# One hybrid attention and state-space layer on 8 cores: one coefficient matrix for the own output, and a first stage with modulation products in column groups

**Trace summary.** The page is one execution under the profiler, slowest core; times in us unless marked ns, Lnnn a source line. Parts: engine busy times, 40 slices in busy tenths (PEclk is TensorE's granted clock), DMA queues, the critical chain, the costliest instruction groups (busy, mean ns, idle before and its releaser), DMA issues.

```text
span 1012.1 us, 13079 instructions; the slowest of 8 cores (997.8 to 1012.1 us)
## 1 busy us (share of the span) xinstructions
PE 906.4 (90%) x4988; PEld 742.1 (73%) x4988; DVE 677.1 (67%) x692; ACT 488.6 (48%) x799; POOL 410.0 (41%) x471
## 2 busy tenths in 40 slices
PE   5869989899899898998999989878899878979997
PEld 1258878687787786877878767567888767867886
DVE  1286976473772764828736558686777568999996
ACT  1343745142332441523414323667677658757874
POOL 0044316635646456455573564774435330000000
PEclk9979999999899999999998999999999999998999
DMA  8921312021121020211200202016433479999994
GB/s 280 290 78 32 104 42 85 21 63 42 42 68 36 23 84 21 64 41 42 84 21 21 84 0 106 2 63 211 157 133 105 127 219 300 328 350 315 330 337 168
DMA packets 34814, 124.45 MB, mean 123 GB/s; under 512 B 5440, under 2 KB 5568, under 8 KB 33472
## 3 DMA queue, kind: packets, MB, share of 16 engines
q1 hardware_dynamic: 32304, 119.61, 36.3%
q10 hardware_dynamic: 2448, 4.00, 1.4%
HBM read 123.07 MB, written 0.52 MB: 122 GB/s over the span
## 4 chain that ended last, share of the span: by engine, by line
PE 49%; DVE 22%; POOL 12%; issue 8%; DMA 5%; ACT 4%; POOLq 0%; SPq 0%; DVEq 0%; ACTq 0%
PE ps_ssd L587 18%; PE ps_e L1966 10%; DVE cv L1000 5%; DVE wt L111 4%; POOL srL L1153 3%; PE ps_ssd L655 3%; DMA late<-in_w_late 2%; POOL srH L1153 2%; DVE cv L998 2%; DMA wm<-in_w_mod 2%; PE ps_a L1424 2%; PE ps_norm L186 2%; PE ps_a L1381 2%; PE ps_a L1436 2%; PE ps_ssd L641 2%
## 5 line engine op out<-in xcount | busy, mean ns | idle before, releaser
L587 PE MATMUL ps_ssd<-hTH,wsH 128*128 128x512 f32 (+1 forms) x576 | 211.9, 368 | 0.0
L587 PE MATMUL ps_ssd<-hTL,wsH 128*128 128x512 f32 (+1 forms) x576 | 205.0, 356 | 0.0
L587 PE MATMUL ps_ssd<-hTH,wsL 128*128 128x512 f32 (+1 forms) x576 | 204.7, 355 | 0.0
L1000 DVE SCALAR_TENSOR_TENSOR cv<-pre,conv,cv 128x1280 f32<-128x1280 f32 x96 | 184.2, 1919 | 3.4
L998 DVE TENSOR_SCALAR cv<-pre,conv 128x1280 f32<-128x1280 f32 x24 | 65.5, 2728 | 172.1 <-POOL pre L1115 172.1
L111 POOL TENSOR_TENSOR wsL<-raw_s,wsH 128x1024 fp32r<-128x1024 f32 x41 | 107.3, 2626 | 44.4 <-ACT wsH L740 44.4
L587 PEld LDWEIGHTS ps_ssd<-hTH,wsL 128*128 128x128 f32 x576 | 109.5, 190 | 16.7 <-issue 1.7
L587 PEld LDWEIGHTS ps_ssd<-hTH,wsH 128*128 128x128 f32 x576 | 109.6, 190 | 16.6 <-issue 1.7
L587 PEld LDWEIGHTS ps_ssd<-hTL,wsH 128*128 128x128 f32 x576 | 109.2, 190 | 15.9
L769 ACT ACTIVATE cv<-cv 128x1280 f32<-128x1280 f32 x24 | 30.6, 1274 | 155.3 <-DVE cv L1000 155.3
L1133 POOL TENSOR_TENSOR xw<-tk,W 128x256 f32<-128x256 f32 x112 | 70.4, 658 | 51.0 <-PE ps_ssd L655 51.0
(11 more groups left out here) (281 smaller groups left out, 1887.1 us busy)
## 6 DMA issues: line engine op xcount, KB each, us to landing
tail_raw<-in_w_tail SPq DMA_DIRECT2D x58, 512.0 KB, 10.6
raw_more<-in_w_tail SPq DMA_DIRECT2D x48, 512.0 KB, 11.8
raw_s<-in_w_front SPq DMA_DIRECT2D x44, 512.0 KB, 3.6
late<-in_w_late SPq DMA_DIRECT2D x32, 512.0 KB, 4.0
wm<-in_w_mod SPq DMA_DIRECT2D x8, 1024.0 KB, 12.1
xt<-in_x SPq DMA_DIRECT2D x8, 512.0 KB, 12.3
wc<-in_w_c SPq DMA_DIRECT2D x8, 512.0 KB, 5.0
raw_more<-in_w_tail ACTq DMA_DIRECT2D x6, 512.0 KB, 6.1
```

Source lines behind the costliest of these rows:

```text
L587: ins = pe.matmul(o[:, 0:width], wp[a][:, kk], h[b][:, kk, tok:tok + width], start=kk == 0 and (a, b) == PARTS[0], stop=kk == KD - 1 and ( ...
L1000: ins = dve.scalar_tensor_tensor(out, tap_at(tap), cw[:, tap:tap + 1], out, ALU.mult, ALU.add)
```

**Old kernel.**

| what | us |
|---|---|
| median of the runs (2 runs, 1010.8 to 1012.23) | 1011.52 |
| the profiled execution's own time | 1013.88 |
| its span on the slowest core, core 5 | 1012.1 |
| spans of all cores | 997.8 to 1012.1 |
| PE busy | 906.4 (90%) |
| DVE, ACT, POOL busy | 677.1, 488.6, 410.0 |

**Computes.**

```python
mod_x = split(silu(c) @ w_mod + b_mod, 6);  mod_c = split(silu(c_ctx) @ w_mod + b_mod, 6)
hc = rmsnorm(ctx, norm1_g) * (1 + mod_c[1]) + mod_c[0]     # 256 context rows
hx = rmsnorm(x, norm1_g) * (1 + mod_x[1]) + mod_x[0]       # 1024 latent rows
proj = h @ w_in      # q and kv compressions, rope key, z, xs | B | C, dt, two gates
xs, bm, cm = split(silu(depthwise_conv(xbc)))              # 5 taps, over the rows
# state space, forwards and backwards, 8 groups of 4 heads, per direction:
a_cum = cumsum(dt * a)
y_diag[i] = sum_j (cm[i] . bm[j]) * exp(a_cum[i] - a_cum[j]) * dt[j] * xs[j]   # j <= i inside the chunk
y_off[i]  = exp(a_cum[i]) * cm[i] @ state_before_the_chunk
y = y_f + flip(y_b) + (d_skip[0] + d_skip[1]) * xs
# then attention of the latent rows, u = y * silu(z), group norm, gates, output projection, MLP
```

**Change tried.** It has two parts, which touch different engines and places.

**The own output.** The two directions share one coefficient matrix. POOL multiplies the two masks by `dt` of each direction and head and adds them (`mixed`, three instructions of 128x512, behind `masked` in its order). DVE multiplies the exponentials by that sum and then by the product of B and C, which it now only copies (128x128). `dtx` is replaced by a copy of the own rows (`xo`), and `own_y` is four matmuls instead of eight.

**The first stage.** All modulation weights but three are loaded behind the first two token tiles and ahead of the other eight; two front weights stand between. The four k-slices of a modulation product go to four groups of 32 output rows, and a matmul with a 0/1 matrix (`sel`, made by a reduction of the identity) adds the four when it turns them. Tiles are turned in pairs; ACT and DVE apply scale and shift while they copy from PSUM, four blocks of 128x256 each, so `modulate` is gone, and `hT` is a ring of two ranges. DVE takes all that is left of `hT`, POOL all that is left of the front weights. The turn of range r+1 stands inside the projection of range r.

```diff
-X_RING, WM_RING = 7, 3
+X_RING, WM_RING, H_RING = 5, 3, 2
 MB = 4
 MOD_HALVES = 2 * MB
-RMS_GROUPS = tuple((t, min(t + 2, NT)) for t in range(0, NT - 4, 2)) + tuple((t, t + 1) for t in range(NT - 4, NT))
-LOADS = ("w", "x", "w", "w", "x", "w", "x", "w", "x", "w", "x", "w", "x", "w") + ("x",) * (NT - 6)
-TURNS_AFTER = {2: (0, 2), 4: (2, 4), 6: (4, 6), 7: (6, 8)}
-TURNS_LATE = range(8, NT)
+QUAD = 32
 RANGES = tuple((t, t + 2) for t in range(0, NT, 2))
-LO_POOL = 3
+TURN_BANK = 4
+LOADS = ("w",) * WM_RING + ("x", "x") + ("w",) * (MOD_HALVES - WM_RING) + ("front", "front") + ("x",) * (NT - 2)
...
+                elif kind == "front":
+                    sp.dma_start(raw[:, n_front], io["w_front"][n_front]).then_inc(raw_in[n_front], 16)
+                    n_front += 1
...
-                        sp.wait_ge(turned, 2 * (t - X_RING) + 2)
+                        sp.wait_ge(turned, KD // 2 * ((t - X_RING) // 2 + 1))
...
-                    k_all = half * KD // 2 + kk
-                    mm = pe.matmul(ps[0:2, b % 2], act_c[:, k_all], wm[:, j % WM_RING, kk], start=k_all == 0, stop=k_all == KD - 1)
+                    mm = pe.matmul(ps[QUAD * kk:QUAD * (kk + 1), b % 2], act_w[:, half * KD // 2 + kk], wm[:, j % WM_RING, kk], start=half == 0, stop=half == 1)
...
+            def turn_pair(r):
+                pe.wait_ge(xn_ok, 2 * r + 2)
+                if r >= 1:
+                    pe.wait_ge(ev_a, r)
+                    pe.wait_ge(ev_v, r)
+                for kt in range(KD):
+                    for j, t in enumerate(range(*RANGES[r])):
+                        ins = pe.transpose(turned_part(kt)[:, j * P:(j + 1) * P], xt[:, t % X_RING, kt * P:(kt + 1) * P], ident)
+                    if kt % 2:
+                        ins.then_inc(turned, 1)
...
-                    ins = pe.transpose(ps[:, 2, 2 * j:2 * j + 2], mrow[0:2, b % 2, c * P:(c + 1) * P], ident[0:2, 0:2])
+                    ins = pe.matmul(ps[:, 2, 2 * j:2 * j + 2], mrow[:, b % 2, c * P:(c + 1) * P], sel[:], start=True, stop=True)
...
             for j in range(MOD_HALVES):
                 products(j)
-                if j == 1:
+                if j == 4:
                     pe.wait_ge(id_in, 16)
-                for t in range(*TURNS_AFTER.get(j, (0, 0))):
-                    turn_tile(t)
-                    if (j, t) == (MOD_HALVES - 1, 6):
-                        turn_rows(MB - 1)
+                    turn_pair(0)
                 if j >= 2 and j % 2 == 0:
                     turn_rows(j // 2 - 1)
-            n_.turn_tile = turn_tile
+            turn_rows(MB - 1)
+            n_.turn_pair = turn_pair
...
+        def evac_a(act, r):
+
+            act.wait_ge(mod_ok, 1)
+            if r >= H_RING:
+                act.wait_ge(lo_v, r - H_RING + 1)
+            s = which(r)
+            for bank in (0, 2):
+                act.wait_ge(turned, KD // 2 * r + bank + 1)
+                for kt in (2 * bank, 2 * bank + 1):
+                    ins = act.activation(hT[:, r % H_RING, kt], turned_part(kt), ACT.Identity, scale=modT[:, KD + kt, s:s + 1], bias=modT[:, kt, s:s + 1])
+            ins.then_inc(ev_a, 1)
...
+        def left(dve, r):
+            dve.wait_ge(hi_ok, r + 1)
+            split(dve, hL[:, :, columns(r)], hT[:, r % H_RING], hH[:, :, columns(r)]).then_inc(lo_v, 1)
...
-                norm.wait_rounded(pe, 0)
-                for a, b in SMALL_PARTS[:2]:
-                    pe.wait_ge(lo_ok if b else hi_ok, SMALL_ITEMS)
-                    for t in range(*RANGES[0]):
-                        small_part(t, a, b)
-                norm.wait_split(pe, 0)
-                for t in range(*RANGES[0]):
-                    small_part(t, *SMALL_PARTS[2]).then_inc(ring_mm, 1)
-                for t in TURNS_LATE:
-                    norm.turn_tile(t)
-                for r, tiles in enumerate(RANGES[1:], 1):
+                last = len(RANGES) - 1
+                for r, (t0, t1) in enumerate(RANGES):
+                    norm.wait_rounded(pe, r)
+                    if r == 0:
+                        pe.wait_ge(lo_ok, SMALL_ITEMS)
+                    for t in (t0, t1 - 1):
+                        ring(t)
+                        if r < last or t == t0:
+                            for a, b in SMALL_PARTS[:2]:
+                                small_part(t, a, b)
+                        if t == t0 and r < last:
+                            norm.turn_pair(r + 1)
                     norm.wait_split(pe, r)
-                    for t in range(*tiles):
-                        ring(t)
-
-                        for halves in (((0, 1),) if t < NT - 1 else ((0,), (1,))):
+                    if r < last:
+                        for t in (t0, t1 - 1):
+                            small_part(t, *SMALL_PARTS[2]).then_inc(ring_mm, 1)
+                    else:
+                        small_part(t0, *SMALL_PARTS[2]).then_inc(ring_mm, 1)
+                        for halves in ((0,), (1,)):
                             for a, b in SMALL_PARTS:
-                                ins = small_part(t, a, b, halves)
-                            if halves == (0,):
-                                ins.then_inc(first_used, 1)
-                        ins.then_inc(ring_mm, 1)
+                                ins = small_part(t1 - 1, a, b, halves)
+                            ins.then_inc(first_used if halves == (0,) else ring_mm, 1)
...
                 for r in range(R):
-                    for d in range(2):
-
-                        ins = pe.matmul(ps[:, 7, r * P:(r + 1) * P], EC[:, d, r * P:(r + 1) * P],
-                                        dtx[:, d, r // 2 * P:(r // 2 + 1) * P], start=d == 0, stop=d == 1)
+                    ins = pe.matmul(ps[:, 7, r * P:(r + 1) * P], EC[:, r * P:(r + 1) * P], xo[:, r // 2 * P:(r // 2 + 1) * P], start=True, stop=True)
...
-            act.wait_ge(norm.mod_mm, MOD_HALVES)
             hi(0)
             hi(1)
-            for n in range(3):
-                norm.rounded(act, n)
-            for t in TURNS_LATE:
-                norm.evac_a(t)
-            norm.rounded(act, 3)
-            hi(2)
-            norm.rounded(act, 4)
-            norm.own_columns(act)
+            norm.square(2)
+            norm.square(3)
+            for r in range(len(RANGES)):
+                norm.evac_a(act, r)
+                norm.rounded(act, r)
+                if r + 2 < len(RANGES):
+                    for t in range(*RANGES[r + 2]):
+                        norm.square(t)
+                if r == 2:
+                    hi(2)
             norm.wait_left(act)
...
-                dve.tensor_tensor(cbm[:], bcast(ps[:, 3, GC:GC + P].unsqueeze(1), 2, P), masks[:, UP:LOW + 1], ALU.mult).then_inc(cbm_ok, 1)
+                if g >= 1:
+                    dve.wait_ge(ec_ok, g)
+                dve.tensor_copy(cbm[:], ps[:, 3, GC:GC + P]).then_inc(cbm_ok, 1)
 
             def own_coefficients(g):
                 dve.wait_ge(cbm_ok, g + 1)
                 dve.wait_ge(e_ok, g + 1)
-                for d in (1, 0):
-                    ins = dve.tensor_tensor(per_head(EC[:, d]), per_head(E), bcast(cbm[:, d].unsqueeze(1), R, P), ALU.mult)
-                ins.then_inc(ec_ok, 1)
+                dve.wait_ge(mix_ok, g + 1)
+                step(dve.tensor_tensor(EC[:], EC[:], both[:, 0], ALU.mult))
+                dve.tensor_tensor(per_head(EC[:]), per_head(EC[:]), bcast(cbm[:].unsqueeze(1), R, P), ALU.mult).then_inc(ec_ok, 1)
...
+            for r in range(len(RANGES)):
+                norm.evac_v(dve, r)
+                if r + 1 < len(RANGES):
+                    for t in range(*RANGES[r + 1]):
+                        norm.scale(t)
+                if r >= 1:
+                    for t in range(*RANGES[r - 1]):
+                        small_out(t)
+                norm.left(dve, r)
...
-                ins.then_inc(dtx_ok, 1)
+                pool.tensor_copy(xo[:], tk[:, OWN, 0:GC]).then_inc(xo_ok, 1)
...
+            def mixed(g):
+
+                if g >= 1:
+                    pool.wait_ge(ec_ok, g)
+                for d in range(2):
+                    ins = pool.tensor_tensor(per_head(both[:, d]), bcast(DT[:, d, g * R:(g + 1) * R].unsqueeze(2), R, P),
+                                             bcast(masks[:, (UP, LOW)[d]].unsqueeze(1), R, P), ALU.mult)
+                step(ins)
+                pool.tensor_tensor(both[:, 0], both[:, 0], both[:, 1], ALU.add).then_inc(mix_ok, 1)
...
+            lo(1)
+            for r in range(1, len(RANGES)):
+                norm.root_pair(r)
+            for i in range(SMALL_ITEMS, SMALL_ITEMS + CQ_ITEMS + 3):
...
                     masked(g - 1)
+                    mixed(g - 1)
...
             mixer.masked(g)
+            mixer.mixed(g)
```

219 lines of the change are left out of this document (81 added, 138 removed).

**After the run.** Change in run time: -1.3%.

| | before | changed |
|---|---|---|
| median of the runs, us | 1010.68 (10 runs) | 997.33 (11 runs) |
| ratio, 95% interval | | 0.9869, [0.9849, 0.9889] |
| span, median of cores 0 to 3 and of 4 to 7, us | 1002.8 and 1003.4 | 989.2 and 989.5 |
| slowest core of the profiled execution | core 5, 1012.1 | core 0, 998.8 |

The account below looks back on a forecast made before the run. First stage bound by DMA, handover, then PE and DVE in turn; loop by PE's waits for masked sums and scaled own output. Stage 13.7 + seam 0.4 + loop 4.6 - behind it 1.65 = 17.05, from 1011.52 to 994.5 us; range 983 to 1008.

Parts of the forecast that it names:

- Start of the projection: First stage: after tile 3 lands, its square, four copies and a rounding, the projection starts at 47.7 us, against 62.6.
- the rest at 43.1: First-stage loads: of 12.1 MB up to tile 3's arrival, 11.1 have come at 40 us, the rest at 43.1.
- A range of 7.52 with PE setting the pace: Projection: 48 matmuls and a turned pair take 7.52 us per range, ACT, DVE and handover less; end at 87.0 us.
- Gain of the stage: First stage: its end moves from 100.75 to 87.0 us, a gain of 13.7.
- Column groups side by side: Modulation products: four groups of output rows run at once, 0.9 us a product instead of 3.59.
- Rival 1: Modulation products: the four groups take turns, 3.59 us each; 2.2 us lost, total 996.7; chance 0.12.
- Seam: Behind the projection: POOL's front-weight items come 2.2 us later, inside PE's 2.59 us wait for DVE; gain 0.4.
- Group loop: Seven groups: own_x's saving on POOL shortens PE's wait by 0.7 us in six groups, 0.4 in one; gain 4.6.
- Rival 2: Clock back sooner at the projection's start (3.5 us) and own_y's 0.9 coming through seven times (6); total 985; chance 0.13.
- Behind the loop: After the last group: mixed takes about 3.8 us on POOL, so root and state operands are late; loss 1.65.
- Rival 3: Group loop: POOL is the bound, mixed meets the convolutions throughout and takes 6.7 us; 9 lost, total 1003.5; chance 0.15.
- Rival 4: First stage: products take turns at PE's lower clock, 7.2 us each; kernel 11.6 us slower, total 1023; chance 0.04.

Follow-up runs that it names:

- copy_first: Changed kernel with ACT's first copy out of PSUM and first rounding ahead of the squares of tiles 2 and 3; projection start 48.3 us, no ratio given.
- groups_undone: Changed kernel with the four matmuls of a modulation product adding up in the same 32 rows; projection start 52.7 us, no ratio given.
- stage_only: Changed kernel with the own output of the kernel before, leaving the first-stage part alone; 1005.44 us, ratio 0.9927 to the kernel before.
- own_y_twice: Changed kernel with every product of own_y computed twice, one over the other; 1010.17 us, ratio 0.9914 to the kernel before.

**Why the prediction came out as it did, by its steps.**

- **Start of the projection, forecast 47.7, measured 50.4.** The chain was right, its times were short. What cost the time is the loads, "the rest at 43.1": on core 0, which starts at 50.02, tile 3's square begins at 44.91, 1.8 us later, and the four copies add 0.4 (1.93, the forecast left out their tail beyond 4 x 0.39). On all eight cores that square waits for its DMA and the copy stands behind it. A second step failed and cost nothing: "last weight 35 to 37, then product, copy, turn and three small instructions". The weight came at 37.43, its product was at the lower clock, and the three took 2.8 beside POOL's subtraction, so the modulation came 6.7 us after its forecast 38. It stayed hidden behind the tile by 1.4 us on core 0, but by less than 0.5 on three other cores, which is luck; copy_first shows it as the next bound.
- **A range of 7.52 with PE setting the pace.** From the start to `cq_own` the forecast had 39.3, the measured is 39.9. The size came out because two errors cancel. The low clock at the start was forecast at 3.5 us; the first range took 9.2 to 10.2 us on the eight cores instead of 7.52, so it cost 1.7 to 2.6. And the claim that the handover always fits did not hold: PE waited 0.43 us for a rounding and 0.92 for the last subtraction on every core, and 1.26 for another rounding on core 0.
- **Gain of the stage, 13.7 against 9.3.** The end at 87.0 was forecast 3.3 too early, as above. The other 1.2 is the reference: the forecast took core 5's 100.75 for what the kernel does, and the median over the cores is 99.5. A gain read from the slowest core alone holds what that core loses by chance.
- **Column groups side by side, 0.9 us a product.** Shown: 2.23 for two at full clock, 1.94 for one at the lower level. On the Trainium skill's page TensorEngine Tiling (Array Packing), section Overview, it is up to 4 times; groups_undone with 3.5 against 1.1 gives 3.2 times, so the trace agrees. Rival 1's price, 2.2 us, was right as well: 2.3 measured.
- **Seam, +0.4 forecast, -0.4 measured.** PE waits 0.8 and 0.9 us for POOL's items, and the wait for cv is 1.8 of the 2.59 before, since DVE's table steps meet POOL's subtractions. The first of the seven waits for srL lies ahead of `own_decays(0)` and is 0.8 shorter, so by estimate the seam alone lost 1.2, and the seven groups gained 7.6. stage_only, where that wait is as before, loses 1.0 there (9.0 to 8.0).
- **Group loop, +4.6 forecast, +6.8 measured.** Each wait came as stated: `own_x` to srL 3.3 to 2.51 (forecast 2.6), `u` to 2.2 (2.1), `mixed` 3.28 + 1.29 = 4.57 (4.65), POOL without idle time ahead of the second edges (core 4):

```profile
382.79 3.28 POOL L1131 TENSOR_TENSOR both<-DT,const 128x512 f32<-128x512 f32 x2
386.15 1.29 POOL L1134 TENSOR_TENSOR both<-both 128x512 f32<-128x512 f32 x1
387.40 0.23 POOL L1090 TENSOR_TENSOR pre<-pre,const 128x14 f32<-128x14 f32 x1
```

  own_y_twice shows that `own_y` by itself is worth nothing. Waits and `own_y` together give 0.5 us per group, where the forecast had 0.7. What the sum lacked is the clock, 0.6 us per group: 0.86 gained behind the wait for srL, 0.25 lost behind the one for `u`. Rival 2 named a sooner clock, but for the start of the projection, and `own_y` coming through, which it does not.
- **Behind the loop, -1.65 forecast, -2.4 measured.** The mechanism was put wrongly: the root waits not for `mixed` in POOL's queue but for ACT (as it did before), and that for DVE's convolution of C, which `mixed` stretches from 2.19 to 4.46.
- Rival 3 (mixed meets the convolutions all through) did not come: 4.57 and not 6.7. Rival 4 fell with the first row of the trace.

So the gain was 13.3 at the median core where 17.05 was forecast: -4.4, -0.8, +2.2 and -0.8 by the four terms. The gain in the loop, mostly clock for which the forecast had no term, hides half of what the first stage lacks, and that is luck; without it the time would be about 999.5, still in the range.

**What to carry to other kernels.**

Behind the longest wait of an engine look at once for the next one in the same chain: srL hid cv, and what hid both was POOL's work beside DVE's convolution. Work that depends on tables alone belongs into a queue's gaps where no other engine is at its long instructions, and a small instruction that only waits (the turn of `u`, the root) belongs behind work that does not need it. Cost an instruction by what runs beside it there, and a gain by the median of the cores, not by the slowest. When a kernel's time moves more than its waits do, look at the granted clock behind every wait of the engine, not only behind the one that was changed.
